# Weight columns streamed in pairs by the down products of a two-block transformer kernel

## The chip, the cores and the metric

The kernel runs on one core of one Trainium2 chip. The metric is the device time of one execution in microseconds, as the median of several runs. The profile is one further execution of the same program, taken by the hardware profiler.

## The reference, cut to what matters

Two transformer blocks run one after the other on 256 tokens of 1024 features, all in float32. The change touches every product that brings a hidden width back to the 1024 features of the residual rows, and the addition that follows it:

```python
# first block
x = x + jnp.einsum("bsd,de->bse", merged, w_out[l])
...
hid = jnp.square(jax.nn.relu(jnp.einsum("bsd,df->bsf", h, w_mlp_in[l])))
x = x + jnp.einsum("bsf,fd->bsd", hid, w_mlp_out[l])
return rmsnorm(x, g_final)
...
# second block, two layers
def post_norm(x, sub, g, b):
    return layer_norm(DN_ALPHA * x + sub, g, b)

def swiglu(x, w1, w3, w2):
    return (jax.nn.silu(x @ w1) * (x @ w3)) @ w2
...
h = post_norm(h, 0.5 * swiglu(h, ffn_w1[layer, 0], ffn_w3[layer, 0], ffn_w2[layer, 0]), ...)
h = post_norm(h, mix, ...)      # mix ends in "@ w_out" (gating unit) or "@ w_o" (attention)
h = post_norm(h, 0.5 * swiglu(h, ffn_w1[layer, 1], ffn_w3[layer, 1], ffn_w2[layer, 1]), ...)
```

`w_mlp_out` has 4096 rows, each `ffn_w2` has 2816, the gating unit's `w_out` 2048, the two attention outputs 1024; all have 1024 columns.

## The kernel before, in words

**Units.** All large weights are cut into units of 128 x 2048 float32 (1 MB). SyncE's queue loads them in one fixed list (`plan_units`) into a ring of three places. ScalarE copies each unit into the tile `split` as type fp32r, which rounds it (the high part); VectorE subtracts that from the original and writes the low part (`low_unit`, line 2090). Activations are kept as a high and a low part too (`hT_hi`, `hT_lo`, `hid_hi`, `hid_lo`). TensorE then makes three products for each pair of tiles, high by high, high by low and low by high (`passes`), so that the sum is close to a float32 product. `split` has three places; the last unit of each stage lies in another tile, `two`. Inside its place a unit starts at column 0, 16, 32 or 48 (`split_shift`): the units `md` and the `w2` of feed-forward 2 at 16, `wout` and `wo` at 48, the other down units at 0.

**Up units** hold 256 columns of a weight over all 1024 rows; their products stream 256 columns each. **Down units** (`wout`, `md`, `w2`, `so`, `wo`; 4 + 16 + 44 + 8 + 4 = 76 of them) hold 256 rows of a weight, as two tiles of 128 rows, over all 1024 columns. Four accumulators, `acc[2b + h]`, one PSUM bank of 128 x 512 each, hold the output of token block b and column half h. For a down unit TensorE loads 128 x 128 of the activations as the stationary operand and streams 512 columns of the unit past it: 2 blocks x 2 tiles x 3 passes x 2 halves = 24 products, in `down_half`, called by `down_split`. Of a stage's last two units `down_last` makes the products bank by bank, so that a bank is finished while the others still run; `half_done` and `unit_used` tell VectorE.

**Loops.** The MLP and the four feed-forwards run in chunks: the up units of chunk c + 1 first, then the down unit of chunk c, in one instruction stream on TensorE with hardware loops in the middle. There is no planner: each engine's order is the order of the code, and semaphores do the rest.

**Norms.** Norm n (2 to 9) follows each stage of down units. `add_rows(n, b, h)` adds a finished bank to the residual rows in place (line 2153, one VectorE instruction of 128 x 512, x32 in all), then come the statistics, the mean and deviation, gain and bias, and TensorE turns the rows (`turn_rows`, line 811) for the next stage. All matrix products are recorded at line 788, the helper `mm`.

Of the kernel before, what the change touches and what calls it, by code (L numbers as in the profile page):

```python
# [26 lines left out]
ALU = mybir.AluOpType  # L27
# [20 lines left out]
ALPHA = (2.0 * 2) ** 0.25  # L48
# [278 lines left out]
def two_blocks(nc, t, out):  # L327
    ctx = ExitStack()
    with ctx:
        def sb(name, shape, dt=F32):  # L330
            return ctx.enter_context(nc.sbuf_tensor(name, shape, dt))
# [12 lines left out]
        acc = banks[4:8]  # L344
# [5 lines left out]
        resid = sb("resid", [P, NB, D])  # L350
# [184 lines left out]
        def tile_ready(eng, name):  # L535

            eng.wait_ge(tile_done, TILES[name][2] + 1)
            return bank_of(name)
# [5 lines left out]
        def frees(name):  # L544
            return tile_read[TILES[name][0]]

        def slot(name):
            return UNITS[name] % SLOTS

# [12 lines left out]
        def chained(eng, step):  # L562

            count = [0]

            def link(ins):
                ins.then_inc(step, 1)
                count[0] += 1
                eng.wait_ge(step, count[0])
            return link  # L570
# [213 lines left out]
        def _(pe):  # L784
            owed = [0]

            def mm(o, lhsT, rhs, start, stop):
                ins = pe.matmul(o, lhsT, rhs, start=start, stop=stop)  # L788
                return ins

            def settle(ins):

                if owed[0]:
                    ins.then_inc(unit_used, owed[0])
                    owed[0] = 0

            def open_tile(name):
                b, held, _ = TILES[name]
                if held:
                    pe.wait_ge(tile_read[b], held)  # L800
                return banks[b]
# [11 lines left out]
            def passes(k, last):  # L813


                return ((0, 0, k == 0, False), (0, 1, False, False), (1, 0, False, k == last))
# [37 lines left out]
            def down_half(unit, act, b, opens=False):  # L854

                for k in range(2):
                    for w, a, start, _ in passes(k, 1):
                        for h in range(2):
                            ins = mm(acc[b * 2 + h][:, :], act(a, k)[:, b * P:(b + 1) * P],
                                     unit[w][:, k, h * 512:(h + 1) * 512], opens and start, False)  # L860
                            settle(ins)
                return ins

            def down_split(unit, act, opens=False):

                for b in range(NB):
                    ins = down_half(unit, act, b, opens)
                ins.then_inc(unit_used, 1)

            def down_last(before, last, n):  # L870


                units = [before]

                def add(u, b, h, ks=range(2)):
                    unit, act = units[u]
                    for k in ks:
                        for w, a, _, stop in passes(k, 1):
                            ins = mm(acc[b * 2 + h][:, :], act(a, k)[:, b * P:(b + 1) * P],
                                     unit[w][:, k, h * 512:(h + 1) * 512], False, stop and u == 1)  # L880
                            settle(ins)
                    return ins

                add(0, 0, 0)
                add(0, 0, 1)
                units.append(last())
                add(1, 0, 0).then_inc(half_done, 1)
                add(1, 0, 1).then_inc(half_done, 1)
                add(0, 1, 0)
                add(1, 1, 0).then_inc(half_done, 1)  # L890
                add(0, 1, 1).then_inc(unit_used, 1)
                for h in range(2):
                    if n < 9:
                        turn_rows(n, 0, h)
                    ins = add(1, 1, 1, (h,))
                ins.then_inc(unit_used, 1)

            def turn_rows(n, b, h):

                rows = xn if n == 2 else resid  # L900
                pe.wait_ge(xn_ready, 4 * n + 2 * b + h + 1)
                o = open_tile(("n", n, b, h))
                for k in range(4):
                    ins = turn(o[:, k * P:(k + 1) * P], rows[:, b, (h * 4 + k) * P:(h * 4 + k + 1) * P])
                    if k == 0:
                        settle(ins)
                ins.then_inc(tile_done, 1)
# [50 lines left out]
            o = open_tile(("vec",))  # L958
# [8 lines left out]
            for i in range(N_PROJ):  # L967
                have(("proj", i))
                for b in range(NB):
                    o = open_tile(("p", i, b))  # L970
# [7 lines left out]
            for f in range(2):  # L978
                o = open_tile(("mk", f))
# [3 lines left out]
            for b in range(NB):  # L983
                o = open_tile(("mv", b))
# [11 lines left out]
            for i in range(-(-N_TURN // 2)):  # L996
                o = open_tile(("turn", i))
# [100 lines left out]
            for j in range(KT // 2):  # L1098
                have(("pswa", j // 2))
                o = open_tile(("mw", j))  # L1100
# [6 lines left out]
            for ft in range(KT):  # L1107
                have(("pdm", ft // 4))
                dm = parts(("pdm", ft // 4), 4)
                cols = slice((ft % 4) * P, (ft % 4 + 1) * P)  # L1110
                o = open_tile(("mg", ft))
# [222 lines left out]
            for i in range(2, 8):  # L1334
                have(("sv", i))
                for b in range(NB):
                    o = open_tile(("sv", i, b))
                    up_tok_split(o[:, 0:S], parts(("sv", i), KT), S, b).then_inc(tile_done, 1)
                owed[0] += 1
            for i in range(8):  # L1340
                have(("su", i))
                for f in range(2):
                    o = open_tile(("su", 2 * i + f))
# [70 lines left out]
            o = open_tile(("ck",))  # L1414
# [8 lines left out]
            o = open_tile(("cv",))  # L1423
# [10 lines left out]
            o = open_tile(("qg",))  # L1434
# [83 lines left out]
            def wo(i):  # L1518
                have(("wo", i))
                pe.wait_ge(attended_ready, 2 * i + 2)  # L1520
                return parts(("wo", i), 2), features(i)
# [40 lines left out]
            pair_probs(N_PAIR - 2)  # L1562
            unit, rows = wo(1)
            down_half(unit, rows, 0)
            pair_values(N_PAIR - 2)
            pair_probs(N_PAIR - 1)
            down_half(unit, rows, 1).then_inc(unit_used, 1)
            pair_values(N_PAIR - 1)
            down_last(wo(2), lambda: wo(3), 8)
# [484 lines left out]
        def _(dve):  # L2054
            link = chained(dve, dve_step)
# [90 lines left out]
            def add_rows(n, b, h):  # L2146

                if b and h:
                    dve.wait_ge(unit_used, UNITS[ACC_DONE[n]] + 1)
                else:  # L2150
                    dve.wait_ge(half_done, 3 * (n - 2) + 2 * b + h + 1)
                r = resid[:, b, h * 512:(h + 1) * 512]
                link(dve.scalar_tensor_tensor(out=r, in0=r, scalar=ALPHA if n >= 4 else 1.0, in1=acc[2 * b + h][:, :],  # L2153
                                              op0=ALU.mult, op1=ALU.add))

            def add_stats(b, h):

# [2 lines left out]
            def add(n, b, h):  # L2160

                add_rows(n, b, h)
                add_stats(b, h)
# [41 lines left out]
            def norm(n):  # L2205

                add(n, 0, 0)
                add(n, 0, 1)
                finish(n, 0)
                add_rows(n, 1, 0)  # L2210
                if n < 9:
                    low_turned(n, 0, 0)
                add_stats(1, 0)
                if n < 9:
                    low_turned(n, 0, 1)
                add(n, 1, 1)
                finish(n, 1)
                if n < 9:
                    for h in range(2):
                        low_turned(n, 1, h)  # L2220

            norm_rows(0)
            o = tile_ready(dve, ("vec",))
# [181 lines left out]
            for j in range(KT // 2):  # L2405
                o = tile_ready(dve, ("mw", j))
# [5 lines left out]
            for ft in range(KT):  # L2412
                o = tile_ready(dve, ("mg", ft))
# [323 lines left out]
            o = tile_ready(dve, ("qt",))  # L2737
# [188 lines left out]
```

## Time and profile before

| | |
|---|---|
| median of 3 runs | 1436.74 us (1436.36 to 1437.99) |
| the profiled execution, its own time | 1436.29 us |
| its span, first to last instruction | 1434.5 us |
| TensorE busy | 1407.9 us, 98% of the span |
| VectorE, ScalarE, GpSimd busy | 65%, 46%, 5% |
| granted TensorE clock, mean | 0.996 of full speed |
| read from HBM | 261.92 MB, 186 GB/s over the span |

Matrix products are pipelined: the recorded duration of one (about 390 ns for 512 columns) overlaps the next. What one costs in a row of them is the time from its start to the next one's start. In a timeline consecutive equal instructions are merged into one line with their count, so the starts of two lines and the count between them give that time.

### The profile page before, as it was taken

To read this page: it belongs to the slowest core of one execution; us is meant where nothing else is said; L and a number is where in the kernel's file an instruction comes from. 1 tells how busy PE (TensorE), PEld (TensorE's weight loads), DVE (VectorE), ACT (ScalarE), POOL (GpSimd) and SP (SyncE) were. 2 spreads that over 40 slices of the span, in tenths; PEclk is the share of its full clock that TensorE was granted. 3 is DMA by queue.
4 is the path that set the end of the run, shared out by engine and by line. 5 is a ranking of instruction groups with operands and counts; after the bars stand their busy time and mean duration, and the time that the engine had idled before them with its cause. 6 is when DMAs were issued, how large, how long until landed. Compare 5 with 4: busy or idle time off the path is not lost.

```text
span 1434.5 us, 25172 instructions
## 1 busy us (share of the span) xinstructions
PE 1407.9 (98%) x10394; PEld 1291.8 (90%) x10394; DVE 932.6 (65%) x1372; ACT 659.2 (46%) x833; POOL 76.9 (5%) x73
## 2 busy tenths in 40 slices
PE   8999999999999999999999999999999999999997
PEld 6989978988899999999889999999999887899996
DVE  6878596555675555758875556666555767755556
ACT  5666544343443444453343434444434468543432
POOL 0000140000100000000020000100000200100000
PEclk9999999999999999999999999999999999999999
DMA  8444564775657767554465656766556430566551
GB/s 276 150 132 132 193 205 157 227 234 188 208 191 235 260 196 229 176 185 169 157 214 191 203 181 210 256 206 206 195 186 199 155 126 28 180 212 195 195 186 59
DMA packets 191525, 268.41 MB, mean 187 GB/s; under 512 B 5740, under 2 KB 164752, under 8 KB 191182
## 3 DMA queue, kind: packets, MB, share of 16 engines
q1 hardware_dynamic: 186336, 250.05, 53.7%
q0 software_dynamic: 4224, 15.91, 3.2%
q10 hardware_dynamic: 878, 1.21, 0.3%
q8 instruction: 64, 1.05, 0.3%
q14 instruction: 23, 0.19, 0.0%
HBM read 261.92 MB, written 4.19 MB: 186 GB/s over the span
## 4 chain that ended last, share of the span: by engine, by line
PE 86%; DVE 7%; ACT 4%; DMA 1%; issue 1%; POOL 0%; SPq 0%; DVEq 0%
PE bank L788 84%; PE bank L811 2%; DVE split L2090 2%; DMA ring<-in_w_in 1%; DVE resid L2184 1%; DVE resid L2192 1%; DVE stats L2158 1%; ACT split L1599 1%; ACT arena L1980 1%; DVE resid L2153 1%; ACT act_out L1622 1%; ACT act_out L1989 0%; ACT xn L1980 0%; DVE hT_lo L2202 0%; DVE shared_rows L2394 0%
## 5 line engine op out<-in xcount | busy, mean ns | idle before, releaser
L2090 DVE TENSOR_TENSOR split<-ring,split 128x2048 fp32r<-128x2048 f32 x217 | 496.1, 2289 | 339.0 <-ACT split L1599 338.6
L788 PE MATMUL bank<-hT_hi,split 128*128 128x256 f32 (+1 forms) x3984 | 698.8, 278 | 1.3 <-DVE hid_lo L2466 0.7
L788 PEld LDWEIGHTS bank<-hT_hi,split 128*128 128x128 f32 (+1 forms) x3984 | 607.1, 188 | 8.5 <-issue 4.7
L1599 ACT ACTIVATE split<-ring 128x2048 fp32r<-128x2048 f32 (+1 forms) x224 | 428.1, 1912 | 321.0 <-PE bank L788 314.9
L788 PE MATMUL bank<-hT_lo,split 128*128 128x256 f32 (+1 forms) x1992 | 551.5, 277 | 0.0
L788 PEld LDWEIGHTS bank<-hT_lo,split 128*128 128x128 f32 (+1 forms) x1992 | 374.2, 188 | 2.1
L788 PE MATMUL bank<-split,hid_hi 128*128 128x512 f32 x992 | 285.7, 394 | 1.6 <-DVEq L2470 0.9
L788 PEld LDWEIGHTS bank<-split,hid_hi 128*128 128x128 f32 x992 | 182.4, 188 | 39.0 <-issue 1.9
L788 PE MATMUL bank<-split,hT_hi 128*128 128x256 f32 (+1 forms) x896 | 172.5, 292 | 2.1 <-ACT act_out L1622 0.6
L788 PE MATMUL bank<-split,hid_lo 128*128 128x512 f32 x496 | 158.0, 392 | 0.0
L788 PEld LDWEIGHTS bank<-split,hT_hi 128*128 128x128 f32 x896 | 140.9, 188 | 9.8 <-issue 4.6
L788 PE MATMUL bank<-split,hT_lo 128*128 128x256 f32 (+1 forms) x448 | 127.3, 290 | 0.0
L1774 ACT ACTIVATE act_out<-bank 128x256 f32<-128x256 f32 (+1 forms) x104 | 43.4, 418 | 182.1 <-PE bank L788 182.0
L788 PEld LDWEIGHTS bank<-split,hid_lo 128*128 128x128 f32 x496 | 93.3, 188 | 20.6
L788 PEld LDWEIGHTS bank<-split,hT_lo 128*128 128x128 f32 x448 | 84.7, 189 | 1.9
L2792 POOL TENSOR_TENSOR split<-ring,split 128x2048 fp32r<-128x2048 f32 x7 | 32.7, 4667 | 732.8 <-ACT split L1599 518.1
L2436 DVE TENSOR_TENSOR hid_lo<-hid,hid_hi 128x256 fp32r<-128x256 f32 (+1 forms) x112 | 51.4, 459 | 3.8
L788 PE MATMUL bank<-arena 64*128 64x256 f32 (+6 forms) x442 | 50.2, 321 | 1.2 <-DVE neg_max L2675 0.8
L2535 DVE SCALAR_TENSOR_TENSOR hid<-act_out,bank 128x256 f32<-128x256 f32 x82 | 34.3, 418 | 24.2 <-ACT act_out L1774 24.1
L788 PEld LDWEIGHTS bank<-arena 64*128 64x128 f32 (+3 forms) x442 | 36.6, 168 | 11.2 <-issue 3.7
L2434 DVE CAST hid_hi<-hid 128x256 fp32r<-128x256 f32 (+1 forms) x112 | 34.8, 310 | 3.8
L1654 ACT ACTIVATE hT_hi<-bank 128x512 fp32r<-128x512 f32 x28 | 16.8, 599 | 39.7 <-PE bank L811 39.7
(217 smaller groups left out, 916.1 us busy)
## 6 DMA issues: line engine op xcount, KB each, us to landing
ring<-in_ffn_w SPq DMA_DIRECT2D x132, 1024.0 KB, 5.2
ring<-in_w_in SPq DMA_DIRECT2D x19, 1024.0 KB, 5.5
ring<-in_w_mlp_in SPq DMA_DIRECT2D x16, 1024.0 KB, 5.6
ring<-in_w_mlp_out SPq DMA_DIRECT2D x16, 1024.0 KB, 5.0
ring<-in_sgu_w_in SPq DMA_DIRECT2D x16, 1024.0 KB, 5.4
ring<-in_sgu_w_out SPq DMA_DIRECT2D x8, 1024.0 KB, 4.9
ring<-in_kv_w SPq DMA_DIRECT2D x6, 1024.0 KB, 5.6
ring<-in_w_out SPq DMA_DIRECT2D x4, 1024.0 KB, 4.8
```

Of the source, the lines that this page charges most:

```text
L788: ins = pe.matmul(o, lhsT, rhs, start=start, stop=stop)
L811: return pe.transpose(o, a, ident[0:n, 0:n])
L1599: act.activation(halves(q if i is None else q + BODY, n)[0], ring[:, u % SLOTS, 0:n], ACT.Copy).then_inc(hi_ready, 1)
L1622: ins = act.activation(hT_tmp[:, kt, b * P:(b + 1) * P], o[:, k * P:(k + 1) * P], ACT.Identity, bias=bias, scale=g)
L1654: act.activation(hT_hi[:, 4 * h:4 * h + 4, b * P:(b + 1) * P], o[:, :].rearrange("p (k s) -> p k s", k=4), ACT.Copy).then_inc(hT_rounded, 1)
L1774: act.activation(act_out[:, b, 0:cols], banks[b][:, 0:cols], func).then_inc(act_ready, 1)
L1980: ins = act.activation(s, s, ACT.Exp, bias=neg_max[:, m, k:k + 1], scale=-1.0, accum_out=row_sum[:, m, k:k + 1])
L2090: dve.tensor_tensor(lo, ring[:, u % SLOTS, 0:n], hi.bitcast(F32), ALU.subtract).then_inc(split_ready, 1)
L2434: dve.tensor_copy(hi, raw).then_inc(hid_rounded, 1)
L2436: return dve.tensor_tensor(lo, raw, hi.bitcast(F32), ALU.subtract)
L2535: dve.scalar_tensor_tensor(out=raw, in0=act_out[:, b, 0:S], scalar=0.5, in1=banks[b][:, S:2 * S], op0=ALU.mult, op1=ALU.mult).then_inc(til ...
L2792: pool.tensor_tensor(lo, ring[:, u % SLOTS, :], hi.bitcast(F32), ALU.subtract).then_inc(split_ready, 1)
```

## The change

No instruction is added, removed or moved; in every engine's queue the same instructions stand in the same order with the same waits. Two kinds of operand change their access pattern.

- `two_streams` turns the 512 columns that a down product streams into 256 pairs: column 0 of the half row and column 256, then 1 and 257, and so on. The two columns of a pair lie 1024 bytes apart in the same partition. The bank is still written in a row, so bank column 2c + t now holds weight column 256t + c.
- `add_rows` puts the columns back. It walks the residual rows as two runs of 256 columns, and the bank with a step of two: its even columns first, then its odd ones (`from_streams`).

```diff
+        def two_streams(cols):
+
+            return cols.rearrange("p (t c) -> p c t", t=2)
+
+        def from_streams(o):
+
+            return o.rearrange("p (c t) -> p t c", t=2)
...
             (down_half)
                             ins = mm(acc[b * 2 + h][:, :], act(a, k)[:, b * P:(b + 1) * P],
-                                     unit[w][:, k, h * 512:(h + 1) * 512], opens and start, False)
+                                     two_streams(unit[w][:, k, h * 512:(h + 1) * 512]), opens and start, False)
...
             (down_last)
-                                     unit[w][:, k, h * 512:(h + 1) * 512], False, stop and u == 1)
+                                     two_streams(unit[w][:, k, h * 512:(h + 1) * 512]), False, stop and u == 1)
...
             (add_rows)
-                r = resid[:, b, h * 512:(h + 1) * 512]
-                link(dve.scalar_tensor_tensor(out=r, in0=r, scalar=ALPHA if n >= 4 else 1.0, in1=acc[2 * b + h][:, :],
-                                              op0=ALU.mult, op1=ALU.add))
+                r = resid[:, b, h * 512:(h + 1) * 512].rearrange("p (t c) -> p t c", t=2)
+                link(dve.scalar_tensor_tensor(out=r, in0=r, scalar=ALPHA if n >= 4 else 1.0,
+                                              in1=from_streams(acc[2 * b + h][:, :]), op0=ALU.mult, op1=ALU.add))
```

## Rows read from the trace of the kernel before

**Rows 1.** The page: busy time by engine, and the granted clock.

```profile
PE 1407.9 (98%) x10394; PEld 1291.8 (90%) x10394; DVE 932.6 (65%) x1372; ACT 659.2 (46%) x833; POOL 76.9 (5%) x73
...
PEclk9999999999999999999999999999999999999999
```

**Rows 2.** The chain that ended last: its shares of the span by line.

```profile
by line: PE bank L788 84.1%; PE bank L811 1.8%; DVE split L2090 1.6%; DMA ring<-in_w_in 1.1%; DVE resid L2184 1.0%; issue 1.0%; DVE resid L2192 0.9%; DVE stats L2158 0.9%; ACT split L1599 0.9%; ACT arena L1980 0.7%; DVE resid L2153 0.7%; AC
```

**Rows 3.** Groups by line and shape: the products of 512 columns, first and last of eight.

```profile
line engine op names shapes xcount | busy us, mean ns | idle before us <-releasers
...
L788 PE MATMUL bank<-split,hid_hi 128*128 128x512 f32 x992 | 285.7, 394 | 1.6 <-DVEq L2470 0.9 <-DVE hid_lo L2436 0.6
...
L788 PE MATMUL bank<-two,hT_lo 128*128 128x512 f32 x16 | 6.2, 389 | 0.0
```

**Rows 4.** Timeline of TensorE (start, length in us): one `w2` unit, columns from 0.

```profile
437.83 0.62 PE L788 MATMUL bank<-split,hid_hi 128*128 128x512 f32 x2
438.29 0.62 PE L788 MATMUL bank<-split,hid_lo 128*128 128x512 f32 x2
...
443.32 0.28 PE L788 MATMUL bank<-hT_hi,split 128*128 128x256 f32 x1
```

**Rows 5.** The same, one `md` unit, columns from 16.

```profile
264.32 0.63 PE L788 MATMUL bank<-split,hid_hi 128*128 128x512 f32 x2
...
269.90 0.28 PE L788 MATMUL bank<-hT_hi,split 128*128 128x256 f32 x1
```

**Rows 6.** The same, two `wout` units in a row, columns from 48; 24 products between.

```profile
189.11 0.62 PE L788 MATMUL bank<-split,hT_lo 128*128 128x512 f32 x2
...
194.56 0.39 PE L788 MATMUL bank<-split,hT_lo 128*128 128x512 f32 x1
```

**Rows 7.** The same, products of 256 columns in an up unit.

```profile
640.10 0.28 PE L788 MATMUL bank<-hT_lo,split 128*128 128x256 f32 x1
640.21 0.39 PE L788 MATMUL bank<-hT_hi,split 128*128 128x256 f32 x2
640.44 0.28 PE L788 MATMUL bank<-hT_lo,split 128*128 128x256 f32 x1
```

**Rows 8.** Busy time by stretch: the `w2` unit, a whole feed-forward chunk, an MLP chunk.

```profile
core 0: us, PE busy (x) PEld busy (x) DVE busy (x) ACT busy (x) POOL busy (x), PEclk, DMA share, GB/s
...
437.83:443.32 5.49, 5.49 (x26) 4.51 (x25) 3.73 (x5) 2.19 (x2) 0.91 (x1) 1.00 0.91 259
...
437.83:454.22 16.39, 16.39 (x122) 15.41 (x121) 9.11 (x10) 6.43 (x5) 0.91 (x1) 1.00 0.81 257
264.32:275.36 11.04, 11.04 (x75) 9.98 (x74) 6.32 (x5) 4.33 (x3) 0.71 (x1) 1.00 0.70 230
```

**Rows 9.** Line 2685 (VectorE; one input read from SBUF with a step of 16 columns).

```profile
engine op xcount: duration ns min/median/max, first and last start us, forms
L2685 DVE TENSOR_TENSOR arena<-bank,xn x2: 241/298/354, 1169.8 to 1170.0; 128x56 f32<-128x56 f32 x1, 128x120 f32<-128x120 f32 x1
L2685 DVE TENSOR_TENSOR arena<-bank,shared_rows x2: 243/294/345, 1186.8 to 1187.0; 128x56 f32<-128x56 f32 x1, 128x120 f32<-128x120 f32 x1
```

**Rows 10.** Groups of VectorE: the additions of the norms, and two contiguous products that read PSUM.

```profile
L2153 DVE SCALAR_TENSOR_TENSOR resid<-resid,bank 128x512 f32<-128x512 f32 x32 | 21.8, 683 | 14.5 <-PE bank L788 13.9 <-DVE stats L2158 0.4
...
L2453 DVE TENSOR_TENSOR hid<-act_out,bank 128x512 f32<-128x512 f32 x14 | 9.6, 687 | 27.1 <-ACT act_out L1774 27.1
...
L2620 DVE TENSOR_TENSOR hid<-bank,arena 128x256 f32<-128x256 f32 x16 | 6.7, 419 | 3.3 <-PE bank L788 3.3
```

## The prediction

> **What bounds the kernel now.** I read the page first, then the chain, then groups by shape, then the timeline of single units. The page says that TensorE is busy for 98% of the span at full granted clock [rows 1], and the chain that ended last runs through matrix products for 84.1% of it [rows 2]. So what a product costs is what the kernel costs, if nothing else is late when it gets cheaper. The stretches answer that: over a whole feed-forward chunk TensorE is busy for all of 16.39 us, while VectorE needs 9.11, ScalarE 6.43 and the transfers 81% of the DMA engines' time; an MLP chunk is alike [rows 8]. A few per cent less on TensorE leave every cover standing.
>
> The change touches the products of 512 columns. The group view has eight such groups, 992 products in the first and 16 in the last [rows 3]; with 496, 96, 96, 48, 48 and 32 between they are 1824, the 76 down units times 24. Their mean of 394 ns overlaps the next product, so I take start to start. A `w2` unit goes from 437.83 to 443.32, 228.8 ns a product [rows 4]; an `md` unit from 264.32 to 269.90, 232.5 ns [rows 5]; 24 products of `wout` take 5.45 us, 227.1 ns [rows 6].
>
> Now the point on which all turns. At full clock (2.4 GHz) 512 columns, one a cycle, are 213.3 ns. The products lose 15.5, 19.2 and 13.8 ns to that. The products of 256 columns go three in 0.34 us, 113.3 ns each [rows 7], against 106.7: a loss of 6.6 ns, half as much for half the columns. So the larger part of the loss is no price per product; it is about one cycle in sixteen columns, a price of the stream. The rest (up to 5.4 ns between the three kinds of unit) goes with the place of the operands, since the units do the same work and differ in the column at which the unit starts and in the tile that holds the activations. Both speak for the reading of operands, not the array, as what holds the stream back. The change alters just that reading.
>
> **The change part by part.** Nothing is moved and no wait is new, so there are two terms.
>
> *The products.* Their whole loss, by kinds of unit: 41 units from column 0 (33 `w2`, 8 `so`) x 24 x 15.5 ns = 15.3 us; 27 from column 16 (16 `md`, 11 `w2`) x 24 x 19.2 = 12.4; 8 from 48 x 24 x 13.8 = 2.6; together 30.3 us, 16.6 ns for each of 1824, so that a mean product takes 229.9. (The last unit of each stage lies in the tile `two`; I count it with its stage. A handful of units wait for VectorE anyway, which I neglect.) This is one end: the pairs can't give more than 30.3 us, because the array still takes 512 columns. No row shows TensorE reading with a step, so the other end has to come from another engine. VectorE reads one input of line 2685 from SBUF with a step of 16 columns: from 56 to 120 elements it takes 113 and 102 ns more, 1.68 ns an element [rows 9]. In a row an element takes (687 - 419) / 256 = 1.05 ns [rows 10]. Were the 0.63 ns paid for each of 512 columns, a product would cost 323 ns more and the kernel 589 us more; were it the ratio, 1.6, it would be 138 ns more and 252 us.
>
> These ends are far apart, and I take a value near the first. The nearest rows are those of the same products on the same engine [rows 4 to 7]. VectorE's step leaves 15 of 16 columns unread, while the pairs read each of the two runs without a gap. If the loss belongs to a run of addresses, each of two runs now advances at half speed and meets its loss half as often per column; if the two losses fall together, half of the 30.3 us is left; if one run is fetched while the other is used, nothing is left. Saved: 15.1 to 30.3, middle **22.7 us**.
>
> Against this stands a rule. The Trainium skill, "Advanced Engine Details and Errata", section "SBUF Cachelines", says that SBUF is read in lines of 16 bytes, that a line wants at least two hits in a row to hide the access, and that a different line at each access is penalised. Taken literally each column of the pairs comes from another line than the column before, and the sum would end far above today's time. Rows 9 bear the rule out for VectorE; no run shows whether TensorE, whose pairs come back to a line four times, remembers two lines. That result is the third rival below.
>
> *The additions.* 32 instructions at 683 ns [rows 10] now read a bank with a step of two. Bounds: nothing (the walk stays one element at a time) and the stepped price of rows 9, 0.63 ns x 512 = 0.32 us each, 10.3 us in all. Not all of it shows: line 2153 has 0.7% of the chain, 10.0 us of its 21.8 us busy [rows 2, 10], the rest runs under products that TensorE still has. So 0 to 4.7 us on the path. A step of two is between a row and a step of 16; I take the middle, **2.4 us**. Were that cover gone too, the price would be the 10.3.
>
> *The sum* goes against the profiled execution's own 1436.3 us, which is 0.4 us under the median of the runs: 1436.3 - 22.7 + 2.4 = **1416.0 us**. The case as a whole spans 1406.0 (all of the loss, additions free) to 1426 (half of it, additions dear).
>
> **The rivals.** *First, the pairs don't do what they say:* the stream is fetched column by column at its own rate whatever the order, and the loss of one in sixteen stays. For it: the loss is the same share in all kinds of unit. Against it: the share moves with the place, 13.8 to 19.2 ns. Then only the additions are left: 1436.3 to 1441, either no change or slightly slower.
>
> *Second, the two runs get in each other's way:* they lie 1024 bytes apart and advance together, and if each brings its own loss to each turn, the loss doubles instead of halving. Place: every down product; price: 16.6 ns x 1824 = 30.3 us, so with the additions 1436.3 + 30.3 + 2.4 = 1469 us, slower. For it: the place of the operands already costs up to 5.4 ns a product [rows 5, 6]. Against it: today's stream and the stationary load both read without a gap, and still lose no more than 19.2. It decides from the point where a down product starts more than 229.9 ns after the one before.
>
> *Third, each column pays for a new access,* as on VectorE: 1436.3 + 252 or + 589, so 1690 to 2030 us. For it: rows 9, the only stepped reads that the trace has. Against it: another engine, and a step that skips what lies between. This is the Trainium skill's rule told above, as a time of this kernel.
>
> **How the numbers follow.** The pairs relieve the stream, 0.44; the stream is indifferent, 0.20; the runs collide, 0.16; each column pays, 0.20. The likeliest gives 1416, its own range is 1405 to 1426. Cases of both signs hold most of the chance, so the range of 8 in 10 has to reach the two nearer rivals and leaves out the third: 1405 to 1470. A measurement of this kernel can tell about 0.2%, 2.9 us, from no change. Faster by more than that: 0.44. Within it: the second case while the additions cost less than 2.9 us, 0.13. Slower: the rest of that case, 0.07, with 0.16 and 0.20, 0.43.
>
> **What would show it.** In the changed kernel's timeline the 24 products of a `w2` unit: 5.12 to 5.3 us from the first to the next up product if the step on the products is right, 5.49 if the stream is indifferent, 5.9 if the runs collide, 8.8 or more if each column pays. The products of 256 columns must stay at 113.3 ns. Line 2153's group: 683 ns if a step of two is free on VectorE, about 1010 at the stepped price; its share of the chain tells whether the cover holds. The prediction is wrong if the products keep their spacing or widen, or if VectorE, at 9.11 of 16.39 us, becomes late in a chunk, which I exclude at this size.

## The result and the profile after

The changed kernel takes **1429.22 us** (median of 5 runs, 1428.71 to 1431.02) against 1436.74 us before (5 runs, 1436.24 to 1437.99): a ratio of 0.995, 95% interval 0.9936 to 0.9965. It is faster by 7.5 us, beyond what the measurement leaves uncertain, and about a third of the 20.7 us in the forecast. The profiled execution takes 1429.09 us. All code lines after the change stand 8 lower, so line 788 is now 796 and line 2153 is now 2161.

The page of the kernel after, answering to [rows 1], and its chain by line, answering to [rows 2]:

```profile
PE 1395.9 (98%) x10394; PEld 1308.6 (92%) x10394; DVE 933.2 (65%) x1372; ACT 657.7 (46%) x833; POOL 76.5 (5%) x73
```

```profile
by line: PE bank L796 83.4%; PE bank L819 1.8%; DVE split L2098 1.6%; DVE resid L2192 1.4%; DVE resid L2200 1.3%; DVE stats L2166 1.2%; DVE resid L2161 1.0%; issue 0.9%; ACT split L1607 0.7%; ACT arena L1988 0.7%; DMA ring<-in_w_in 0.7%; AC
```

TensorE is still the bound. Its mean granted clock is 0.994 against 0.996; the part of the difference that falls on products is one short stretch at half speed, which stands below with the waits. Four VectorE lines of the norms (2192, 2200, 2166, 2161) have grown from 3.5% of the chain to 4.9%; that is a share of the chain and no cost, and the waits behind them are counted below.

First the products that were changed. The timeline of TensorE in the kernel after, one `w2` unit, answers to [rows 4]; the first line of [rows 3] is now the first of the second fence, from the groups by shape:

```profile
435.95 0.60 PE L796 MATMUL bank<-split,hid_hi 128*128 128x512 f32 x2
436.39 0.59 PE L796 MATMUL bank<-split,hid_lo 128*128 128x512 f32 x2
...
441.13 0.28 PE L796 MATMUL bank<-hT_hi,split 128*128 128x256 f32 x1
```

```profile
L796 PE MATMUL bank<-split,hid_hi 128*128 128x512 f32 x992 | 271.4, 380 | 1.5 <-DVEq L2478 0.9 <-DVE hid_lo L2444 0.6
L796 PE MATMUL bank<-hT_hi,split 128*128 128x256 f32 x3968 | 708.6, 280 | 1.4 <-DVE hid_lo L2474 0.7 <-DVE split L2098 0.5
```

24 products take 441.13 - 435.95 = 5.18 us, 216.0 ns each by the unrounded starts, 2.7 ns above the 213.3 of the array. An `md` unit, which took 232.5 ns a product [rows 5], now takes the same 216.0 (the one from 253.68 us). So the products gained what they should. But the last line is a group of products that the change doesn't touch, and it costs more (sum and mean) than in the kernel before, whose line is:

```profile
L788 PE MATMUL bank<-hT_hi,split 128*128 128x256 f32 x3968 | 696.0, 278 | 1.3 <-DVE hid_lo L2466 0.7 <-DVE split L2090 0.4
```

Each up sequence, cut out by the start of its first product and the start of the next down unit, shows how. The view is the busy time by stretch (TensorE alone; the count in brackets holds a product or two of the neighbours). Before, a feed-forward chunk's 96 up products and an MLP chunk's 48:

```profile
443.32:454.23 10.91, 10.91 (x97) 1.00 0.75 256
269.90:275.36 5.46, 5.46 (x50) 1.00 0.70 196
```

After: one `w2` unit, the up sequence ahead of it and the one behind it, then an MLP chunk's:

```profile
core 0: us, PE busy (x), PEclk, DMA share, GB/s
435.95:441.13 5.18, 5.18 (x26) 1.00 0.89 246
424.64:435.95 11.31, 11.31 (x97) 1.00 0.72 242
441.13:452.03 10.90, 10.90 (x97) 1.00 0.80 269
...
248.03:253.68 5.65, 5.65 (x49) 1.00 0.80 215
```

A sequence runs either fast, at 10.90 / 96 = 113.5 ns a product as before, or slow, at 117.8. Within a slow one the spacing is 117.8 almost from its first to its last product; a fast one takes 116 to 123 for its first three to five products and then keeps 113.5. In feed-forwards 0, 1 and 3 slow and fast sequences follow each other in turn; in the MLP (`md`) and in feed-forward 2, the two whose units begin at column 16, all are slow (but for the MLP's first). That is 37 slow sequences of 50.

The slow spacing is not new. Before, all 50 of these sequences were fast, but other stages of that kernel held slow products of the same kind (`hT` streamed past `split`). Its timeline of TensorE ahead of the MLP:

```profile
145.02 0.28 PE L788 MATMUL bank<-hT_lo,split 128*128 128x256 f32 x1
...
149.96 0.28 PE L788 MATMUL bank<-hT_lo,split 128*128 128x256 f32 x1
```

The 42 products from the one start to the other take 4.94 us, 117.6 ns each. Of some 5,870 intervals between such products 1,003 lay between 116 and 124 ns before, and 3,735 after.

The starts of all products in both traces, added up by kind, give the account (us between TensorE's first and last product). An interval behind a 512-column product counts as a wait beyond 245 ns; the up products are the 5,952 that stream `hT`, and what an interval of theirs has beyond 127 ns is in "all else":

| | before | after | difference |
|---|---|---|---|
| products of 512 columns | 420.1 | 395.1 | -25.0 |
| up products of 256 columns | 679.9 | 692.4 | +12.5 |
| waits behind products of 512 columns | 8.3 | 12.0 | +3.7 |
| all else | 316.3 | 317.6 | +1.3 |
| sum | 1424.6 | 1417.1 | -7.5 |

The waits lie at the stages' ends. The view of TensorE's waits shows the releasers, of after and of before:

```profile
PE bank L819 <- DVE resid L2200: 4.5, 6, 1.6
PE bank L819 <- DVE xn L2123: 2.5, 1, 2.5
PE bank L819 <- DVE xn L2198: 2.2, 1, 2.2
PE bank L796 <- DVE hT_lo L2408: 1.7, 1, 1.7
```

```profile
PE bank L811 <- DVE resid L2192: 2.9, 5, 0.9
PE bank L811 <- DVE xn L2190: 1.9, 1, 1.9
...
PE bank L788 <- DVE hT_lo L2400: 1.1, 1, 1.1
```

(The wait for line 2123 is in the first 60 us, ahead of every down product; before it was 1.3 us, and the difference is in "all else".)

Not all of the two last differences is waiting. Behind the wait for line 2198, at the end of the `wout` units, TensorE has 14 products up to the next ones of 256 columns. Busy time by stretch, after and, below it, before; the column behind TensorE's busy time is the granted clock:

```profile
212.57:216.35 3.78, 3.78 (x14) 0.57 0.12 47
```

```profile
212.46:214.99 2.53, 2.48 (x15) 1.00 0.09 36
```

After, TensorE stood idle for 2.2 us ahead of this stretch, and from 213.34 to 214.76 us the granted clock is 0.50 (1.2 GHz); two products of 512 columns there start 426 and 428 ns before the next. Before, it stood idle for 1.9 us there, and the clock stayed at 2.4 GHz. The same products take 1.25 us longer; of this the account holds about 0.6 us under the waits and 0.7 under "all else".

The longest of line 2200's waits, 1.6 us, is at the end of the gating unit's output, and the timeline of after shows why an earlier bank brings little there:

```profile
712.26 4.66 POOL L2800 TENSOR_TENSOR split<-ring,split 128x2048 fp32r<-128x2048 f32 x1 [125.82 <-DVE split L2098]
715.25 2.22 DVE L2192 SCALAR_TENSOR_TENSOR resid<-resid,mv,gain_rows 128x512 f32<-128x512 f32 x1
...
718.51 0.66 PE L819 MATMUL bank<-const,resid 128*128 128x128 f32 x4 [1.64 <-DVE resid L2200]
```

VectorE's line 2192 takes 2.22 us in place of its usual 0.75 and ends 0.55 us behind GpSimd's subtraction. Before, the same pair ended 0.54 us apart (GpSimd at 721.61, VectorE at 722.15 us, after 1.98 us). TensorE's last product ahead of the wait starts 5.55 us earlier than before (716.49 against 722.04), GpSimd's subtraction ends only 4.69 us earlier (716.92).

### The profile page after: what moved, and what is told of

It reads as the page before. It is cut to its first block, busy times and chain, and to the rows that moved or that the text cites. A ratio compares the mean times of both kernels' runs of the same rounds, so it can differ in the third digit from the quotient of the medians.

```text
span 1427.4 us, 25172 instructions
## 1 busy us (share of the span) xinstructions
PE 1395.9 (98%) x10394; PEld 1308.6 (92%) x10394; DVE 933.2 (65%) x1372; ACT 657.7 (46%) x833; POOL 76.5 (5%) x73
## 4 chain that ended last, share of the span: by engine, by line
PE 85%; DVE 9%; ACT 4%; issue 1%; DMA 1%; POOL 0%; SPq 0%; DVEq 0%; ACTq 0%
PE bank L796 83%; PE bank L819 2%; DVE split L2098 2%; DVE resid L2192 1%; DVE resid L2200 1%; DVE stats L2166 1%; DVE resid L2161 1%; ACT split L1607 1%; ACT arena L1988 1%; DMA ring<-in_w_in 1%; ACT act_out L1997 0%; ACT act_out L1630 0%; ACT arena L1680 0%; ACT xn L1988 0%; DVE hT_lo L2210 0%
## 5 line engine op out<-in xcount | busy, mean ns | idle before, releaser
L796 PE MATMUL bank<-hT_hi,split 128*128 128x256 f32 (+1 forms) x3984 | 711.3, 280 | 1.4 <-DVE hid_lo L2474 0.7
L796 PEld LDWEIGHTS bank<-hT_hi,split 128*128 128x128 f32 (+1 forms) x3984 | 614.4, 189 | 7.8 <-issue 4.7
L796 PE MATMUL bank<-hT_lo,split 128*128 128x256 f32 (+1 forms) x1992 | 557.1, 280 | 0.0
L796 PE MATMUL bank<-split,hid_hi 128*128 128x512 f32 x992 | 271.4, 380 | 1.5 <-DVEq L2478 0.9
L796 PE MATMUL bank<-split,hid_lo 128*128 128x512 f32 x496 | 151.6, 380 | 0.0
```

## The experiments

**The additions alone.** The kernel before with only the additions' reading changed; against the changed kernel, the down products are back in rows.

```diff
-                                     two_streams(unit[w][:, k, h * 512:(h + 1) * 512]), ...
+                                     unit[w][:, k, h * 512:(h + 1) * 512], ...
```

> The kernel before, with only the additions of the norms changed: the bank read with a step of two, the residual rows as two runs (the products still stream in a row, so columns end up in the wrong places). If the additions cost nothing, as the group of the changed kernel suggests (683 ns before and after), the time is that of the kernel before, 1436 to 1438 us. If a share of the missing gain is theirs (the prediction's stepped price of up to 4.7 us), it is 1439 to 1441 us and the group's mean rises towards 1010 ns.

Measured: 1436.66 us (10 runs) against 1436.17 (13 runs), ratio 1.0002, interval 0.9992 to 1.0012. VectorE's groups by shape have the addition at

```profile
L2157 DVE SCALAR_TENSOR_TENSOR resid<-resid,bank 128x512 f32<-128x512 f32 x32 | 21.9, 683 | 14.5 <-PE bank L792 13.9 <-DVE stats L2162 0.4
```

683 ns, as in a row [rows 10]. A step of two in PSUM is free for this VectorE instruction, and this half of the change costs nothing.

**The distance of the two runs.** The changed kernel, with the columns of a pair 4 (16 bytes) apart in the MLP, and 8, 16, 32 and 128 in feed-forwards 0 to 3.

```diff
-            return cols.rearrange("p (t c) -> p c t", t=2)
+            return cols.rearrange("p (g t c) -> p g c t", t=2, c=n)
```

> The changed kernel with other distances between the two columns of a pair, stage by stage (columns are then added in the wrong places): 4 columns (16 bytes) in the MLP, 8, 16, 32 and 128 columns in feed-forwards 0 to 3; the gating unit and the attention keep 256. If any two runs that are read in turn relieve the stream, all stages show down products of 216.0 ns as at 256. If it takes two runs in different parts of the memory, the short distances (16 to 64 bytes) keep the old 227 to 232 ns or come out dearer, and the long ones show 216.

Measured: 1424.83 us. Busy time by stretch of this kernel: an MLP down unit at 4 columns, the up sequence behind it, a `w2` unit at 8 columns.

```profile
254.22:259.40 5.18, 5.18 (x26) 1.00 0.82 271
259.40:264.85 5.45, 5.45 (x49) 1.00 0.79 204
433.78:438.96 5.18, 5.18 (x26) 1.00 0.93 245
```

Every down unit runs at 216.0 ns. The gain needs two runs in turn, not two halves of the row. The MLP's up sequences became fast but for the first, those of feed-forward 2 alternate: what a down unit leaves behind depends on the distance, though it takes the same time.

**Steps, and more than two runs.** Columns with a step of 2 in the MLP, 4 in feed-forward 0, 16 in feed-forward 1; four runs in turn in feed-forward 2, eight in feed-forward 3.

```diff
-            return cols.rearrange("p (t c) -> p c t", t=2)
+            return cols.rearrange("p (c t) -> p t c", t=n)   (a step of n)
+            return cols.rearrange("p (t c) -> p c t", t=n)   (n runs in turn)
```

> The changed kernel with other walks over the 512 columns (columns are then added in the wrong places): even columns first and then odd ones (step 2, 8 bytes) in the MLP, step 4 (16 bytes) in feed-forward 0, step 16 (64 bytes) in feed-forward 1, four runs in turn in feed-forward 2, eight runs in turn in feed-forward 3. If TensorE pays for each new line of 16 bytes as VectorE does, steps 4 and 16 cost 1.6 to 2.4 times a product in a row (370 to 550 ns) and step 2 less than that; four and eight runs then cost more than two. If TensorE reads each column by itself and only neighbours at the same time get in each other's way, all steps stay at or under 232 ns.

Measured: 1717.7 us. By stretch, down units with a step of 2 and of 4, with four runs and with eight:

```profile
264.39:275.25 10.86, 10.86 (x26) 1.00 0.82 219
...
530.87:541.92 11.05, 11.05 (x26) 1.00 0.93 286
1193.18:1199.90 6.72, 6.72 (x26) 1.00 0.59 178
...
1500.63:1512.32 11.69, 11.69 (x26) 1.00 0.57 179
```

That is 452.5, 460.4, 280.0 and 487.1 ns a product; a step of 16 gives 432.6. So the price that the third rival feared exists on TensorE too: any of these steps about doubles a product (the smaller price that was expected for a step of 2 did not come), and with four or eight runs the turn-taking itself costs. Of the orders tried, two runs are the one that gains.

**A product ahead of the up products.** One more product, read in a row, opens an up sequence: 64 columns in the MLP, 128 in feed-forward 1's second chunk alone and in all of feed-forward 2, 256 in all of feed-forward 3. The product that follows overwrites its result.

```diff
+            def nudge(o, n):
+                mm(o[:, 0:n], hT_hi[:, 0, 0:P], hT_hi[:, 0, 0:n], True, True)
```

> The changed kernel with a short extra product (overwritten by the next) ahead of the up products: 64 columns in every MLP chunk but the first two, 128 columns in one chunk of feed-forward 1 (the second), 128 in every chunk of feed-forward 2, 256 in every chunk of feed-forward 3. Theory: the spacing of a run of up products (113.5 or 117.8 ns) is set by how it starts and is carried from run to run. Then after the one extra product in feed-forward 1 the alternation of slow and fast chunks turns over for all chunks behind it, and where the extra product stands in every chunk the spacing changes for the whole stage (all 113.5 would give back 3 us in the MLP, 4 us in feed-forward 2, 2 us in 3, less 0.05 to 0.1 us a chunk for the extra products). Rival: the slow chunks come from addresses (banks and chunk tiles alternate) or from the other engines' reads and writes at that time; then the same chunks stay slow, and only the extra products' 0.05 to 0.1 us each are added.

Measured: 1428.98 us, with the extra products in it. Feed-forward 2, slow throughout in the changed kernel (11.31 us), takes 10.96 and 11.36 us in turn for its 96 up products. In feed-forward 3 every sequence is fast, 97 products with the extra one in 11.01 us. The MLP alternates between 5.54 and 5.73 us for its 48. The single product in feed-forward 1 changed nothing behind it, against the theory. So a sequence is not slow by its own addresses: what comes just ahead of it matters. By what rule, this run doesn't tell.

**Which down products decide.** Pairs in the last two products of a unit (MLP), in the units of even chunks (feed-forward 0) or of odd chunks (1), in a unit's first 12 products (2) or its last 12 (3).

```diff
-            return cols.rearrange("p (t c) -> p c t", t=2)
+            return cols.rearrange("p (t c) -> p c t", t=2) if way[0](*at) else cols
```

> Only some of the down products take pairs, so that the bank holds two orders at once and the output is not the reference's: in the MLP only the last two products of each unit; in feed-forward 0 the units of even chunks, in feed-forward 1 those of odd chunks; in feed-forward 2 the first 12 products of a unit (token block 0), in feed-forward 3 the last 12; all elsewhere. Theory L (what the last products before an up sequence leave behind sets its spacing): the MLP's up sequences at 117.8 ns as in the changed kernel; in feed-forward 0 and 1 every sequence behind a unit in rows at 113.5; feed-forward 2, whose units end in rows, at 113.5 throughout; feed-forward 3 alternates as in the changed kernel. Theory M (addresses: the place of the hidden columns and the bank decide, which alternate with the chunk): feed-forwards 0 and 1 are alike but for which chunks are slow only where the pairs allow it, and 2 and 3 both as in the changed kernel. Theory N (the down unit's whole length shifts the start of the sequence against something that goes on by itself): no order in it, values between. Time by the sums: the 512 columns gain about 13 us of the 25, the ups give back 3 to 10: 1427 to 1434 us.

Measured: 1437.94 us, above the expected 1427 to 1434: by the account above, the products of 512 columns gain 11.3 us on the kernel before, the up products give back 7.5, the waits and all else 5.0. By stretch: feed-forward 0, a unit in pairs and its up sequence, a unit in rows and its own; then a sequence of feed-forward 2, and one of 3.

```profile
421.97:427.15 5.18, 5.18 (x26) 1.00 0.89 285
427.15:438.46 11.31, 11.31 (x97) 1.00 0.70 240
438.46:444.06 5.60, 5.60 (x26) 1.00 0.92 257
444.06:454.96 10.90, 10.90 (x97) 1.00 0.77 254
...
982.65:993.96 11.31, 11.31 (x98) 1.00 0.55 185
...
1275.63:1286.53 10.90, 10.90 (x98) 1.00 0.58 194
```

In feed-forwards 0 and 1 alike the sequence behind a unit in pairs is slow and the one behind a unit in rows fast, at either chunk place; so the chunk's addresses (theory M) don't decide. Theory L falls by its other half: units that end in rows are followed by slow sequences in feed-forward 2, units that end in pairs by fast ones in feed-forward 3 and the MLP (5.46 us). The times are one of two, with no values between as theory N would have them. Of what was thought of, a state that the whole unit passes on is left. In this run the sequence ahead of each unit in pairs was fast; in the changed kernel, where it was slow, the one behind was fast. A unit in rows behind a slow sequence takes 5.60 us, behind a fast one 5.49 [rows 4]: what stands ahead costs a down unit time as well. (The difference between rows 4 and rows 5 is not of this kind, since both units stand behind fast sequences.)

**Turning the state over.** The changed kernel with one unit in rows: the first of feed-forward 1, and, as a control, the second of feed-forward 0. Feed-forward 3 with the last 12 products of each unit in rows. `md` and feed-forward 2's `w2` from column 0.

```diff
-    if name[0] == "md" or name[0:2] == ("w2", 2):
-        return SHIFT // 2
...
+            way[0] = lambda n, b: n != 1     (ffn 0: pairs in all units n but the second)
+            way[0] = lambda n, b: n != 0     (ffn 1: in all but the first)
+            way[0] = lambda n, b: b == 0     (ffn 3: in token block 0 alone)
```

> The changed kernel with one down unit of feed-forward 1 in rows (the first, behind which the changed kernel's first up sequence is slow, 11.31 us) and one of feed-forward 0 (the second, behind which it is fast, 10.90 us); in feed-forward 3 the last 12 products of every unit in rows; and the units of the MLP and of feed-forward 2 from column 0 in place of 16. The bank then holds two orders in feed-forwards 0, 1 and 3, and the output is not the reference's. Theory S (a state goes from sequence to sequence: behind a unit in rows the up products are fast, and a unit in pairs from column 0 turns fast into slow and slow into fast): feed-forward 1 begins fast, slow, fast, and all its later sequences are turned over against the changed kernel; feed-forward 0 stays as it was (fast, then slow again); the MLP and feed-forward 2 alternate slow and fast, 0.2 and 0.4 us for every second chunk less, 2 to 4 us in all; the time about 1425 to 1427 us. Theory M (the chunk's own addresses decide, the bank and the hidden columns' place): feed-forward 1 differs in its first sequence alone, and then goes on fast, slow as before. Theory P (the unit's first column decides alone): the MLP and feed-forward 2 become fast throughout. Feed-forward 3, with rows at the end of the unit: fast throughout if the last 12 products decide, since its units begin at column 0.

Measured: 1426.08 us. By stretch, feed-forward 1 of this kernel, and below it the same chunks' sequences in the changed kernel; the last two lines of the first fence are two MLP sequences in a row.

```profile
743.90:749.39 5.49, 5.49 (x26) 1.00 0.60 191
749.39:760.30 10.91, 10.91 (x98) 1.00 0.59 194
...
765.48:776.79 11.31, 11.31 (x97) 1.00 0.56 187
781.97:792.87 10.90, 10.90 (x97) 1.00 0.59 194
247.55:253.01 5.46, 5.46 (x50) 1.00 0.81 211
258.19:263.85 5.66, 5.66 (x50) 1.00 0.79 195
```

```profile
750.75:762.06 11.31, 11.31 (x97) 1.00 0.54 187
767.25:778.14 10.89, 10.89 (x97) 1.00 0.61 194
783.33:794.64 11.31, 11.31 (x98) 1.00 0.56 187
```

One unit in rows turned over feed-forward 1's order to its end, all nine sequences; the control stayed as it was, and the MLP and feed-forward 2 now alternate. Feed-forward 3, with each unit half in rows, is fast throughout (10.91 us), as it was in the run above with the other half in rows. Theory S held at each place that it named, and the time is in its 1425 to 1427 us. So, in these runs: behind a unit in rows the up products are fast; a unit in pairs from column 0 turns fast into slow and slow into fast; from column 16 at this distance the sequence behind it is slow in either case.

**Up products in pairs too.** If the loss belongs to reading one run, the up products' own stream has it as well. The changed kernel, and in the chunks the 256 token columns are streamed as pairs from the two token blocks; VectorE puts them back when it multiplies the hidden tile (4,608 products: 14 MLP chunks of 48, and 10, 10, 11 and 10 feed-forward chunks of 96).

```diff
-                        ins = mm(o, unit[w][:, k, c0:c0 + n], act[a][:, k, :], start, stop)
+                        tokens = act[a][:, k, :]
+                        ins = mm(o, unit[w][:, k, c0:c0 + n], two_streams(tokens) if pairs else tokens, start, stop)
...
-                    dve.scalar_tensor_tensor(out=raw, in0=act_out[:, b, 0:S], scalar=0.5, in1=banks[b][:, S:2 * S], ...
+                    dve.scalar_tensor_tensor(out=raw.rearrange("p (t c) -> p t c", t=2),
+                                             in0=from_streams(act_out[:, b, 0:S]), scalar=0.5,
+                                             in1=from_streams(banks[b][:, S:2 * S]), ...
```

> The changed kernel, and the products of 256 columns in the MLP's and the feed-forwards' chunks take their moving columns in pairs as well (token c and token c + 128 in turn); VectorE puts the columns back when it multiplies the two halves of a hidden tile, by reading the bank and ScalarE's copy of it with a step of two. About 4,900 products of 256 columns change, which start every 113.5 or 117.8 ns in the changed kernel; the array needs 106.7. Theory A (the loss of one cycle in sixteen columns belongs to a single run of addresses whatever the product's length, and so does what makes a sequence slow): every sequence runs at 108 to 110 ns, without two kinds of chunk, and the kernel takes 1429.2 - 4,900 x 5 to 8 ns = 1390 to 1405 us. Theory B (at 256 columns the weight load of 128 columns is what is late, and the fast and slow spacing are two ways in which loads and products fall in step): the sequences stay at 113 to 118 ns and the kernel at 1422 to 1432 us. Theory C (two runs in both operands' neighbourhood collide with the weight load): over 118 ns, over 1432 us. The multiplication on VectorE (a step of two in SBUF, 419 ns in a row) may cost up to 160 ns more for each of 256 columns, under cover.

Measured: **1407.46 us** (4 runs) against 1436.84 (7 runs), ratio 0.9793, interval 0.9777 to 0.9809: the best version. By stretch a `w2` unit and the up sequence behind it, and an MLP sequence; then VectorE's multiplication by shape, first the feed-forwards' in the kernel before, then both in this one.

```profile
430.69:435.87 5.18, 5.18 (x26) 1.00 0.86 243
435.87:446.59 10.72, 10.72 (x98) 1.00 0.80 276
258.27:263.63 5.36, 5.36 (x50) 1.00 0.82 181
```

```profile
L2535 DVE SCALAR_TENSOR_TENSOR hid<-act_out,bank 128x256 f32<-128x256 f32 x82 | 34.3, 418 | 24.2 <-ACT act_out L1774 24.1
...
L2547 DVE SCALAR_TENSOR_TENSOR hid<-act_out,bank 128x256 f32<-128x256 f32 x82 | 37.4, 456 | 20.1 <-ACT act_out L1783 20.1
L2462 DVE TENSOR_TENSOR hid<-act_out,bank 128x512 f32<-128x512 f32 x14 | 11.7, 834 | 25.8 <-ACT act_out L1783 25.8
```

Between theories A and B. As A says, the two kinds of sequence are gone: all but the first of each stage run at 111.6 ns (10.72 / 96). But that is 4.9 ns above the array's 106.7, where A expected 1 to 3; what these are the runs don't tell. VectorE pays 456 in place of 418 ns and 834 in place of 687 (line 2453 of [rows 10]), 5 us in all, under cover.

**The up products alone.** The same with the down products and additions in rows, as before.

> The kernel before (down products and additions in rows), and only the products of 256 columns of the chunks in pairs, with the same putting back on VectorE. Theory A: the up sequences at 108 to 110 ns from about 113.4, the down products stay at 226.7 to 232.5 ns: 1436.7 - 4,900 x 4 ns = about 1417 us (1411 to 1421). Theory B: the ups stay at 113.3 ns: 1436 us. If paired ups disturb the down products as paired downs disturb the ups, the down products start later than every 232.5 ns.

Measured: 1426.93 us. By stretch, a `w2` unit and its up sequence:

```profile
436.01:441.52 5.51, 5.51 (x26) 1.00 0.87 248
441.52:452.24 10.72, 10.72 (x97) 1.00 0.77 266
```

The time is again between theory A (1411 to 1421) and theory B (1436). The ups take the same 10.72, the down unit 5.51 against 5.49 before [rows 4]. The four kernels together (us) show where the expected gain went:

| | down products in rows | down products in pairs |
|---|---|---|
| up products in rows | 1436.74 | 1429.22 |
| up products in pairs | 1426.93 | 1407.46 |

With the ups in rows, pairs on the down products bring 7.5 us. With the ups in pairs they bring 19.5, close to the forecast. The 12.0 us between the two answer to the 12.5 of the account, by which the up products take 679.9 and 692.4 us in the first row of the table, and 670.2 and 670.1 in the second. (1426.93 is one run; the others are medians. Between the first 20 us and the end, the profiled executions of the right column have one and two stretches at 1.2 GHz, those of the left none. The additions alone had one too, so it is not shown that the pairs bring them.)

## Why the prediction was wrong

**What bounds the kernel: right.** TensorE is busy for 98%, and no cover in a chunk failed.

**The products: right, and a little more.** Forecast 22.7 us of a possible 30.3, measured 25.0; the spread between kinds of unit is gone. The reading behind it, that the loss is a price of the stream and not of the product, fits the down products: 216.0 ns at every distance. Its support from the up products ("half as much for half the columns") was luck: it holds for 113.3 ns and not for 117.8, and in pairs the ups still lose 4.9 ns where the downs, twice as long, lose 2.7.

**The additions: nothing in place of 2.4 us.** The measured value is the lower bound that the text gave. The row of line 2685, an SBUF read with a step of 16 [rows 9], was no guide to a step of two in PSUM.

**"Nothing is moved and no wait is new, so there are two terms": this is the step that failed.** It took the up products' 113.3 ns [rows 7], read from three products, as their own, a price that a neighbour can't change, and listed it under what must stay. It was one of two spacings, and which one a sequence in the chunks gets depends on the down unit and the up sequence ahead of it. Before, every unit was read in rows and every sequence in the chunks was fast, so no row showed what pairs would do; but that these products have a second spacing, 117.6 ns, stood in the trace ahead of the MLP. Pairs made 37 of the 50 sequences slow: +12.5 us. The sum had no term for this. That a state goes from sequence to sequence is shown by the unit that turned over all that followed; what the state is stays open. The slow spacing is not explained by the place of the unit alone, by the chunk's addresses, or by how a unit ends.

**"A handful of units wait for VectorE anyway, which I neglect": 3.7 us.** Where a stage ends in VectorE's norm, and at the end of the gating unit behind GpSimd's subtraction, TensorE arrives earlier and waits longer. The sum counted the units of the stages' ends as if each nanosecond of theirs counted. About 0.6 of the 3.7 us, and 0.7 of the 1.3 of all else, are the products at 1.2 GHz behind one of these waits; the forecast had no such term.

Against the profiled execution of before, 1436.3 - 25.0 + 12.5 + 3.7 + 1.3 = 1428.8 us, against its 1429.1 after.

**The rivals.** The stream was not indifferent and the runs don't collide (216.0 ns, not 229 or more). For the third, the runs show that a step about doubles a product, while two runs in turn cost less than one. A step costs 204 to 232 ns more a product, between the 138 and 323 that the prediction worked out from VectorE's rows, but pairs are not such a step. The Trainium skill ("Advanced Engine Details and Errata", section "SBUF Cachelines") says that at least two hits on a 16-byte line are needed to absorb the access, and that a different line at each access is penalised. These runs don't follow that on TensorE: a step of two columns has two hits on each line and costs 452.5 ns, and pairs change the line at every column and cost 216.0.

**Range and sign.** The time is inside the range and faster, as the likeliest case said, but 3 us above that case's own range of 1405 to 1426. The whole range reached to 1470 for the sake of the rivals, so that it holds the time is little merit. The case had no rival of the kind that came true: the step works, and a neighbour gives half of it back.

## What to carry to other kernels

A cheaper instruction can change the spacing of others that keep their code; so after a change compare the start-to-start time of every large group, not only of the one that was touched. Before a change, look for a second spacing of the same product anywhere in the trace: where there is one, a spacing read in one place is no constant, and what a group does behind its present neighbours says no more than that. In this kernel the streams of this type gained most when all large groups were read as two runs in turn, and a step about doubled a product.

## What the runs showed of the hardware

- A product of 512 columns (fp32r, 128 x 128 stationary) starts every 227 to 233 ns when its columns are read in a row, every 216.0 when they come from two runs in turn, whether these lie 16, 32, 64, 128, 512 or 1024 bytes apart; 280.0 from four runs, 487.1 from eight; 452.5, 460.4 and 432.6 with a step of 8, 16 and 64 bytes.
- Up products of 256 columns in a row have two spacings, 113.5 and 117.8 ns, at full granted clock. A sequence of 48 or 96 keeps one but for its first products, and which one depends on the sequence ahead of it, across 24 down products. In two runs they have one, 111.6.
- VectorE's addition reads PSUM with a step of two at 683 ns for 512 columns, as in a row. With an SBUF input of step two as well, and an output in two runs, 256 columns go from 418 to 456 ns and 512 from 687 to 834.
- A VectorE instruction of 0.75 us that started during a GpSimd subtraction of 4.66 us ended 0.55 us behind it (0.54 before).
- At a granted clock of 0.50 (1.2 GHz) two products of 512 columns started 426 and 428 ns before the next.
